# Forgetting attention with two heads' scores on the row halves of TensorE and the decay in bias tiles

## The edit

The tiles of q and k hold two heads each without zero halves; the scores of the even head are taken on partitions 0 to 63 and those of the odd head on 64 to 127, each from 64 rows, issued in turn into banks 0, 1 and 3, 4; the block of 256 keys of both heads goes to bank 2. The decay is stored to DRAM and, for each head, spread to 128 partitions by four DMAs into one of four bias tiles; GpSimd adds the causal mask to their last 128 columns, and VectorE's reduction reads this tile in the mask's place. Turned pieces go through banks 6 and 7 in turn, ScalarE's copies of them stand between its exponentials, turned weights have a fourth buffer, and a pair's output has bank 5 alone. TensorE's stream goes by pairs f: scores but for the odd head's last block, turning of the two heads of pair f-1, values of pair f-2, then the odd head's last block. Normalising q and k takes one instruction for a tile of two heads. Three semaphores of the feed-forward stages are shared between layers, with counts that go on (left out below).

```diff
+        if u in k.ahead:
+            k.ahead[u](sp)
...
-    q = k.work(at, KT, 2, SEQ); at += KT * 2 * SEQ
-    kT = k.work(at, KT, 2, SEQ); at += KT * 2 * SEQ
+    q = k.work(at, KT, SEQ); at += KT * SEQ
+    bias = [k.work(at + i * 4 * SEQ, 4, SEQ) for i in range(2)]; at += KT * SEQ
+    kT = k.work(at, KT, SEQ); at += KT * SEQ
+    bias += [k.work(at + i * 4 * SEQ, 4, SEQ) for i in range(2)]; at += KT * SEQ
...
-    pT = k.work(at, 3, NC)
+    pT = [k.work(at + i * NC, NC) for i in range(3)] + [k.sq[:, :, :].rearrange("p a b -> p (a b)")[:, 0:NC]]
...
-    blocks = ((3, 0, 0, 0), (2, 1, 0, 512), (0, 1, 3 * P, 896), (1, 2, 0, 1024))
-    turns = ((3, ((0, 0), (0, 1), (0, 2), (0, 3)), 0, 512),
-             (4, ((1, 1), (1, 2), (1, 3), (3, 3)), 512, 1024),
-             (5, ((2, 2), (2, 3)), 1024, 1280))
+    rsq = k.sq
+    decay_rows = k.nc.dram_tensor("fox_decay_rows", (HEADS, SEQ), F32).ap()
+
+    zero, f_s, c_s, raw_s, qk_s, masked_s = (k.sem("fox_" + n) for n in (
+        "h_zeroed", "f_logit", "decay_ready", "raw_ready", "qk_ready", "bias_masked"))
+    bias_put = [k.sem(f"fox_bias_put{i}") for i in range(2)]
+    s_full = [k.sem(f"att_scores{p}") for p in range(2)]
+    p_s, t_full, o_full, e_s, pt_s, max_s, o_s = (k.sem("att_" + n) for n in (
+        "p_ready", "turned", "o_full", "exp_done", "pt_ready", "max_ready", "o_read"))
+    BLOCKS = (((3, 0, 0), (2, 1, 0), (0, 1, 3 * P), (1, 2, 0)), ((3, 3, 0), (2, 4, 0), (0, 4, 3 * P), (1, 2, 0)))
+    FULL = (1, 2, 2, 3)
+    turns = ((((0, 0), (0, 1), (0, 2), (0, 3)), 0, 512),
+             (((1, 1), (1, 2), (1, 3), (3, 3)), 512, 1024),
+             (((2, 2), (2, 3)), 1024, 1280))
     put = {0: 0, 1: 512, 3: 896, 2: 1024}
-    at_p = {i: c0 for i, bank, b0, c0 in blocks}
-    start_early = k.psum.base["fox_out"] % NB < 2
+    at_p = {3: 0, 2: 512, 0: 896, 1: 1024}
+    start_early = k.psum.base["fox_out"] % NB in (0, 3)
...
-        def scores(n):
-            for j, (i, bank, b0, c0) in enumerate(blocks):
-                K_ = (i + 1) * P
-                if n:
-                    e.wait_ge(e_s, 4 * (n - 1) + (1, 3, 3, 4)[j])
-                b = k.bank[bank][:, b0:b0 + K_]
-                mm = e.matmul(b, q[:, n // 2, n % 2, i * P:K_], kT[:, n // 2, n % 2, 0:K_], start=b0 == 0, stop=True,
-                              skip_group_check=True)
-                if j != 1:
-                    mm.then_inc(s_full, 1)
+        e.wait_ge(qk_s, 2 * KT)
+
+        def score(f, p, j):
+            i, bank, b0 = BLOCKS[p][j]
+            K_, r = (i + 1) * P, slice(p * HD, (p + 1) * HD)
+            if j == 3:
+                if f or p:
+                    e.wait_ge(e_s, 4 * (2 * f + p))
+            elif f:
+                e.wait_ge(e_s, 4 * (2 * f - 2 + p) + (1, 3, 3)[j])
+            mm = e.matmul(k.bank[bank][:, b0:b0 + K_], q[r, f, i * P:K_], kT[r, f, 0:K_], start=b0 == 0, stop=True,
+                          skip_group_check=True)
+            if j != 1:
+                mm.then_inc(s_full[p], 1)
+
+        def scores(f):
+            for j in range(3):
+                for p in range(2):
+                    score(f, p, j)
+            score(f, 0, 3)
 
         def turn(n):
             e.wait_ge(p_s, 4 * n + 4)
-            for j, (bank, pairs, c0, c1) in enumerate(turns):
-                if n:
-                    e.wait_ge(pt_s, 3 * (n - 1) + j + 1)
+            for j, (pairs, c0, c1) in enumerate(turns):
+                m = 3 * n + j
+                if m >= 2:
+                    e.wait_ge(pt_s, m - 1)
                 for d, (kb, i) in enumerate(pairs):
-                    mm = e.transpose(k.bank[bank][:, d * P:(d + 1) * P],
+                    mm = e.transpose(k.bank[6 + m % 2][:, d * P:(d + 1) * P],
                                      pr[:, n % 3, at_p[i] + kb * P:at_p[i] + (kb + 1) * P], k.ident[:, :])
                 mm.then_inc(t_full, 1)
...
+            if f:
+                e.wait_ge(o_s, f)
             for kb in range(4):
                 for p in range(2):
                     h = 2 * f + p
-                    mm = e.matmul(k.bank[6 + f % 2][p * HD:(p + 1) * HD, kb * P:SEQ], v[:, kb, h * HD:(h + 1) * HD],
-                                  pT[:, h % 3, put[kb]:put[kb] + SEQ - kb * P], start=kb == 0, stop=kb == 3,
+                    mm = e.matmul(k.bank[5][p * HD:(p + 1) * HD, kb * P:SEQ], v[:, kb, h * HD:(h + 1) * HD],
+                                  pT[h % 4][:, put[kb]:put[kb] + SEQ - kb * P], start=kb == 0, stop=kb == 3,
                                   skip_group_check=True)
             mm.then_inc(o_full, 1)
...
-        for n in range(HEADS + 4):
-            if n < HEADS:
-                scores(n)
-            if 0 <= n - 2 < HEADS:
-                turn(n - 2)
-            if n >= 4 and n % 2 == 0:
-                values((n - 4) // 2)
+        for f in range(KT + 2):
+            if f < KT:
+                scores(f)
+            if 1 <= f <= KT:
+                turn(2 * f - 2)
+                turn(2 * f - 1)
+            if f >= 2:
+                values(f - 2)
+            if f < KT:
+                score(f, 1, 3)
...
-            if n == 2:
-                e.wait_ge(c_s, 1)
-                e.wait_ge(zero, 4)
-                for p in range(2):
-                    e.dma_start(kT[(1 - p) * HD:(1 - p) * HD + 1, :, p, :], c[p:HEADS:2, :]).then_inc(c_put, 16)
...
-        def exps(n):
-            for j, (i, bank, b0, c0) in enumerate(blocks):
-                K_ = (i + 1) * P
-                e.wait_ge(max_s, 3 * n + bank + 1)
-                if n >= 3:
-                    e.wait_ge(t_full, 3 * (n - 2))
-                e.activation(pr[:, n % 3, c0:c0 + K_], k.bank[bank][:, b0:b0 + K_], ACT.Exp, scale=-1.0,
-                             bias=nm[:, 4 * n + j:4 * n + j + 1], accum_out=tot[:, 4 * n + j:4 * n + j + 1]).then_inc(e_s, 1)
-
-        def copies(n):
-            for j, (bank, pairs, c0, c1) in enumerate(turns):
-                e.wait_ge(t_full, 3 * n + j + 1)
-                if n >= 3:
-                    e.wait_ge(o_full, (n - 3) // 2 + 1)
-                e.copy(pT[:, n % 3, c0:c1], k.bank[bank][:, 0:c1 - c0]).then_inc(pt_s, 1)
-
-        e.wait_ge(qk_s, 3 * KT)
+        def exp(n, j):
+            i, bank, b0 = BLOCKS[n % 2][j]
+            K_, c0 = (i + 1) * P, at_p[i]
+            e.wait_ge(max_s, 3 * n + FULL[j])
+            if n >= 3:
+                e.wait_ge(t_full, 3 * (n - 2))
+            e.activation(pr[:, n % 3, c0:c0 + K_], k.bank[bank][:, b0:b0 + K_], ACT.Exp, scale=-1.0,
+                         bias=nm[:, 4 * n + j:4 * n + j + 1], accum_out=tot[:, 4 * n + j:4 * n + j + 1]).then_inc(e_s, 1)
+
+        def keep_turned(n, j):
+            pairs, c0, c1 = turns[j]
+            e.wait_ge(t_full, 3 * n + j + 1)
+            if n >= 4:
+                e.wait_ge(o_full, (n - 4) // 2 + 1)
+            e.copy(pT[n % 4][:, c0:c1], k.bank[6 + (3 * n + j) % 2][:, 0:c1 - c0]).then_inc(pt_s, 1)
+
+        e.wait_ge(qk_s, 2 * KT)
         for n in range(HEADS + 2):
-            if n < HEADS:
-                exps(n)
-            if 0 <= n - 2 < HEADS:
-                copies(n - 2)
+            for j in range(4):
+                if n < HEADS:
+                    exp(n, j)
+                if n >= 2 and j < 3:
+                    keep_turned(n - 2, j)
...
-                if t < KT:
-                    op0 = e.scalar_tensor_tensor(q[0:HD, t, 0, :], raw[0:HD, t % 8, :], k.small[0:HD, 42:43],
-                                                 rsq[0:HD, t % 2, 0:SEQ], ALU.mult, ALU.mult)
-                    link(e, k, op0)
-                    e.scalar_tensor_tensor(q[HD:P, t, 1, :], raw[HD:P, t % 8, :], k.small[HD:P, 42:43],
-                                           rsq[HD:P, t % 2, 0:SEQ], ALU.mult, ALU.mult).then_inc(qk_s, 1)
-                else:
-                    for p in range(2):
-                        rows = slice(p * HD, (p + 1) * HD)
-                        e.scalar_tensor_tensor(kT[rows, t - KT, p, :], raw[rows, t % 8, :], pcol(k, "fox_k_gain")[rows, :],
-                                               rsq[rows, t % 2, 0:SEQ], ALU.mult, ALU.mult).then_inc(qk_s, 1)
+                o_, by = (q[:, t, :], k.small[:, 42:43]) if t < KT else (kT[:, t - KT, :], pcol(k, "fox_k_gain"))
+                e.scalar_tensor_tensor(o_, raw[:, t % 8, :], by, rsq[:, t % 2, 0:SEQ], ALU.mult, ALU.mult).then_inc(qk_s, 1)
...
-        def maxima(n):
-            for j, (i, bank, b0, c0) in enumerate(blocks):
-                e.wait_ge(s_full, 3 * n + bank + 1)
+        def maxima(n, which):
+            e.wait_ge(masked_s, n + 1)
+            for j in which:
+                i, bank, b0 = BLOCKS[n % 2][j]
+                e.wait_ge(s_full[n % 2], 3 * (n // 2) + FULL[j])
                 b = k.bank[bank][:, b0:b0 + (i + 1) * P]
-                op = e.tensor_tensor_reduce(b, b, causal[:, (3 - i) * P:4 * P], scale=-1.0, scalar=-NEG, op0=ALU.add, op1=ALU.min,
```

(132 more changed lines are left out.)

## What the kernel has to compute

```python
def fox_mixer(h, w_in, b_f, q_gain, k_gain, w_out):
    u = h @ w_in
    q, k, v, f_logit = split(u, [1024, 2048, 3072])
    q = rms_norm(heads(q), q_gain)
    k = rms_norm(heads(k), k_gain)
    log_f = log_sigmoid(f_logit + b_f)
    c = cumsum(log_f, axis=tokens)           # one row for each head
    # for each head and each block of 128 queries:
    s = q_block @ k.T * 64 ** -0.5
    s = s + c[queries] - c[keys]             # c[queries] falls out of the softmax
    s = where(key <= query, s, -1e30)
    o = softmax(s) @ v
    return o @ w_out
```

## Baseline

| engine | busy us | share of the span |
|---|---|---|
| TensorE (PE) | 2837.2 | 98% |
| VectorE (DVE) | 1873.5 | 65% |
| ScalarE (ACT) | 755.2 | 26% |
| GpSimd (POOL) | 349.6 | 12% |

### Its profile

One profiled execution on the slowest core, in us unless ns is written; L12 is line 12 of the kernel. 1 busy time (PEld: TensorE's weight loads), 2 busy tenths in 40 slices (PEclk: granted clock), 3 DMA queues, 4 the chain that ended last, 5 costly groups with the idle time before them and its releaser, 6 DMA issues.

```text
span 2882.7 us, 41911 instructions
## 1 busy us (share of the span) xinstructions
PE 2837.2 (98%) x17485; PEld 2422.1 (84%) x17485; DVE 1873.5 (65%) x2657; ACT 755.2 (26%) x1409; POOL 349.6 (12%) x382
## 2 busy tenths in 40 slices
PE   9999999999999999999999999999999999999999
PEld 8888888888678888888788888888888867888888
DVE  5577765466677774554766588888545435888753
ACT  1513410023532430012456621111010373211201
POOL 0312000120003000010033210111110021111101
PEclk9999999999999999999999999999999999999999
DMA  4222232322012313121200132222222100222320
GB/s 147 71 88 88 74 102 67 95 76 86 30 48 71 117 59 117 59 91 45 64 3 4 32 103 88 88 88 81 81 88 88 59 1 30 88 88 88 110 80 31
DMA packets 190055, 209.87 MB, mean 73 GB/s; under 512 B 9524, under 2 KB 182668, under 8 KB 189868
## 3 DMA queue, kind: packets, MB, share of 16 engines
q1 hardware_dynamic: 189676, 207.11, 22.3%
q10 hardware_dynamic: 192, 0.08, 0.0%
HBM read 205.04 MB, written 2.10 MB: 72 GB/s over the span
## 4 chain that ended last, share of the span: by engine, by line
PE 91%; DVE 5%; ACT 2%; issue 1%; POOL 0%; DVEq 0%; ACTq 0%; POOLq 0%
PE pp L277 57%; PE pp L497 9%; PE pp L151 7%; PE pp L275 3%; PE pp L3685 2%; PE pp L2891 1%; DVE arena L360 1%; PE pp L1947 1%; PE pp L2874 1%; PE pp L3662 1%; PE pp L2402 1%; PE pp L3719 1%; PE pp L2845 1%; PE pp L1971 1%; PE pp L1958 1%
## 5 line engine op out<-in xcount | busy, mean ns | idle before, releaser
L277 PE MATMUL pp<-arena 128*128 128x256 f32 (+2 forms) x7952 | 1741.6, 381 | 8.4 <-DVE arena L1579 2.2
L277 PEld LDWEIGHTS pp<-arena 128*128 128x128 f32 x7952 | 1506.4, 190 | 241.3 <-issue 5.8
L497 PE MATMUL pp<-arena 128*128 128x256 f32 x1248 | 269.7, 379 | 0.0
L497 PEld LDWEIGHTS pp<-arena 128*128 128x128 f32 x1248 | 236.7, 190 | 32.8
L372 ACT COPY arena<-pp 128x512 f32<-128x512 f32 (+2 forms) x54 | 31.4, 582 | 678.9 <-PE pp L277 575.2
L151 PE MATMUL pp<-arena 128*128 128x256 f32 (+2 forms) x928 | 204.7, 382 | 1.5 <-DVE arena L1302 1.5
L151 PEld LDWEIGHTS pp<-arena 128*128 128x128 f32 (+1 forms) x928 | 172.6, 186 | 32.3 <-DMA arena<-in_lru_w_in_dram 1.6
L1324 POOL TENSOR_TENSOR sq<-sq 128x512 f32<-128x512 f32 (+2 forms) x41 | 70.4, 1717 | 827.7 <-ACT sq L1315 824.6
L3441 ACT ACTIVATE arena<-arena,par 128x528 f32<-128x528 f32 (+1 forms) x88 | 67.5, 814 | 380.4 <-DVE arena L3473 380.4
L360 DVE TENSOR_TENSOR arena<-arena 128x256 f32<-128x256 f32 (+8 forms) x148 | 153.5, 1056 | 5.6 <-POOL arena L3517 2.4
L3517 POOL TENSOR_TENSOR arena<-arena 128x528 f32<-128x528 f32 (+1 forms) x44 | 70.8, 1608 | 489.0 <-DVE arena L3485 489.0
(11 more groups left out here) (430 smaller groups left out, 3146.2 us busy)
## 6 DMA issues: line engine op xcount, KB each, us to landing
arena<-in_ffn_up_dram SPq DMA_DIRECT2D x44, 1024.0 KB, 5.1
arena<-in_mlp_w_dram SPq DMA_DIRECT2D x40, 1024.0 KB, 6.1
arena<-in_mlp_w_dram SPq DMA_DIRECT2D x48, 512.0 KB, 4.5
arena<-in_ffn_down_dram SPq DMA_DIRECT2D x16, 1408.0 KB, 7.4
arena<-in_fox_w_in_dram SPq DMA_DIRECT2D x12, 1024.0 KB, 5.3
arena<-in_lru_w_in_dram SPq DMA_DIRECT2D x8, 1024.0 KB, 6.6
arena<-in_lru_w_out_dram SPq DMA_DIRECT2D x4, 1024.0 KB, 5.0
arena<-in_fox_w_out_dram SPq DMA_DIRECT2D x4, 1024.0 KB, 5.3
```

Source lines behind the costliest of these rows:

```text
L277: return pe.matmul(k.pp[seventh(k, name, n, i) % NB][:, j, 0:hw], stationary[i][:, kk, j * P:(j + 1) * P], moving[i][:, kk, :], start=kk = ...
L497: mm = pe.matmul(bank[:, j * GW:(j + 1) * GW], w[:, kk, j * P:(j + 1) * P], x[:, kk, :], start=first and j == 0 and kk == 0, stop=kk == 1, ...
```

## Expected

TensorE limited attention at 9.0 us a pair; the new order's ring would take 10.0. Pairs of 6.3 and 8, six taking 60, and 10 at the end give 84 us, 7 more: 2893 us, range 2883 to 2903.

## Timing with the edit

The kernel needs nearly the same time, 0.35% more.

The changed kernel takes 2897.44 us (median of six runs, 2891.9 to 2898.25), the kernel before 2886.44 us beside it: a ratio of 1.0035, 95% interval 1.0022 to 1.0048.

A forecast was written before the change was run, and what follows sets the result against it.

The forecast's parts named there:

- the ring: Attention's pair loop: odd head's last scores wait behind values, last turning and ScalarE's copy; 10.0 us a pair against 9.0.
- The sum: Attention, first scores to last output copy: first two pairs, six more and the end take 84 us, 7 more than before.
- the first two pairs: Start of attention: estimated at 6.3 and 8 us.
- six pairs: Attention after its first two pairs: estimated at 60 us in all.
- the end: End of attention: turning, two values in one bank and the last copies, estimated at 10 us.
- the spreading of the decay by DMA: Transfers during attention, 640 KB a head: given nothing, for four buffers and an idle queue.
- The row halves: TensorE's scores in attention: if row halves run side by side, a pair loses one round, about 2.2 us.
- TensorE's rest: TensorE's work in attention after losing one round of scores: some 7 us a pair.
- VectorE's 7.4: VectorE's work in attention: by estimate 7.4 us a pair, unchanged.
- The way to the other side: Attention: if exponentials hide the values' wait, VectorE's 7.4 us sets the pair, about 2875 us; chance of faster 0.18.

## Review

### Why the prediction was right

- **The main cause, a ring through the new order.** The kernel is slower because a pair of heads takes 9.9 us instead of 9.0, and a ring sets that: a chain of waits through the engines that closes on itself once a pair. The prediction said that the odd head's last scores stand behind the values, these behind the last turning, this behind a copy that ScalarE makes after the odd head's first exponential, and that VectorE waits for it; 10.0 us a pair. The trace shows each link, VectorE idling 1.93 us. Term by term the ring measured 3.3 us from the even head's first exponential to the odd head's (said 3.5), 1.35 to the last turning (1.3), 0.4 to the values (0.4), 2.3 to the last scores (2.3), 0.8 to the last reduction (0.7) and 1.7 to the next pair's first exponential (1.8). With the values alone moved ahead of the odd head's turning the kernel fell from 1.0035 (1.0022 to 1.0048) to 1.0010 (1.0002 to 1.0019) of the time before, and its early pairs took 8.3 us. With the new transfers and the masking alone left out for twelve of sixteen heads the pair stayed at 9.89 us. So the ring set it.

- **The sum.** 84 us were said for attention, counted to the end of the last output copy, 7 more than before; the trace has 85.1 (745.4 to 830.5, the copy's 0.7 us included), 7.8 more. Six pairs at 0.9 us are 5.4 of this, and the rest lies in filling and draining, where near 823 us the clock was at half. The sum came so near by some luck: the first two pairs, said at 14.3 us, took 12.7 (745.4 to 758.0), six pairs 59.4 for 60, and the end, said at 10, took 13.0 (817.5 to 830.5). The range, 2883 to 2903 us, held 2897.4.

- **What was forecast too small.** 2893 us was said. In the profiled execution, 2891.96 us, attention also begins 2.0 us later, which the prediction did not count: the removed memsets had kept GpSimd's copy out of VectorE's way, and beside it a subtraction took 2.06 instead of 1.22 us, after which TensorE was granted half its clock for a while. With the copy put off this was gone from the trace, but the time changed by no more than the runs spread. The median lies another 5.5 us above the profiled execution, and the granted clock goes with it: the mean over the span was 0.998 and 0.999 at 2891.9 us, and 0.995 and 0.996 at 2897.4 to 2898.3. The kernel before shows the same: of 71 runs measured beside the experiments, the 17 at 0.999 average 2883.7 us and the 20 at 0.997 2887.3. Stretches at half clock cost enough for this: in related kernels, pairs that held one took 11.3 to 13.1 us in place of 9.9. Where they lie in the four longer runs no trace shows; with TensorE's gaps filled and the clock whole throughout attention the kernel still took 2897.1 us in the median, so they need not lie there. Why some runs have more of them stays open.

- **What was wrong without showing in the time.** The prediction gave the spreading of the decay by DMA, 640 KB a head, nothing, for its four buffers and an idle queue. Only two heads' transfers may be in flight, since a wait for the masking of head n-2 stands before them, and so a head took 4.8 us on average, 9.6 a pair: a second ring, nearly as long as the first. It shows when the first is opened: a head still took 4.7 us, and VectorE waited up to 1.67 us for GpSimd's masking. With four heads in flight alone there was no gain (1.0049, 1.0035 to 1.0062); with both opened the pair fell to 8.3 us and the kernel to 2881.66 us, 0.9985 (0.9976 to 0.9994) of the time before.

- **The row halves.** They run side by side, as the prediction argued from the values' column halves: 2.68 us for two heads' scores against 2.43 for one, while the longest single product takes 693 ns against 697. The Trainium skill, "TensorEngine Tiling (Array Packing)", under Key Properties, says that different tiles can execute weight loads and matmuls in parallel; this trace agrees. The gain was given as 2.2 us a pair and TensorE's rest as some 7. With both rings opened the pair is 8.3 us, 7.8 of it TensorE's own, so a gain of 0.7 us a pair was left of an estimated 1.6 (9.0 less VectorE's 7.4). Two terms were sized wrongly: from start to start the scores of a pair fell from 4.4 to 2.6 us, 1.8 and not 2.2, and the turning of a head, now cut in two by a wait for ScalarE's copy, takes 0.3 us more of TensorE.

- **The way to the other side.** The prediction said that it ends near 2875 us if the values' wait is hidden and VectorE's 7.4 us set the pair. With that wait hidden and the transfers deep enough it ended at 2881.7 us, since TensorE, not VectorE, was the limit again.

### What to carry to other kernels

When work is taken off the limiting engine, follow the in-order streams once around before counting the gain: here one position in TensorE's stream (values before or after a turning that waits) was worth 1.6 us a pair (9.9 to 8.3), nearly as much as the 1.8 us of scores that were saved. Here two rings of nearly the same length hid each other, and opening one alone showed a part of the gain or nothing; leave the suspected work out to see which one acts, and then open both. The number of transfers in flight is the smaller of the buffers and what the semaphores let stand open: four tiles and two semaphores gave two.

### What the runs showed of the hardware that was not expected

- GpSimd and VectorE slow each other by amounts that count: a VectorE subtraction of 128x1024 went from 1.22 to 2.06 us beside a GpSimd copy, which took 1.39 us there and 1.04 where it was put off; and a scaling of 512 keys and fewer took up to 1.43 us beside a masking, against at most 0.49 without any. The Trainium skill, "GPSIMD Engine Reference", under Specifications, says that GpSimd shares its SBUF interfaces with VectorE and contends with VectorE instructions that have two SBUF inputs or run in a two-port mode. For the subtraction, which has two inputs in SBUF, this trace agrees; in which mode the scaling ran no run here shows.
- Products on the two row halves overlapped although three of one half were issued before three of the other: 2.96 us for two heads' scores, against 2.68 in alternation.
- Removing the cause of one stretch at half clock mostly brought another. All seven traces with GpSimd's copy early have one that begins between 588 and 591 us, and none of the six with the copy put off has it; but five of these six have one that begins between 750 and 758 us, against one of the seven. No gain in time could be measured.
